# A hybrid trunk layer on one core: another order of the steps of the head, with the constants' transposes and the first modulation rows ahead of the token tiles

## The chip, the cores and the metric

The program runs on one core of one Trainium2 chip. The metric is the device time of one execution in microseconds. Several runs are made, and their median counts.

## The reference, cut to what matters

Two groups of tokens, 128 of a prompt (group 0) and 512 of a sample (group 1), pass one trunk layer with shared weights. Five tiles of 128 tokens make the 640 columns of everything that follows. The change lies in what comes ahead of the first projection:

```python
xs = x_sample + grid_sincos(T, D_MODEL)                       # the sample alone gets a position
mod = silu(cond) @ ada_w + ada_b                              # 6 vectors of 1024 for each group
sh1, sc1, gt1, sh2, sc2, gt2 = [mod[:, i] for i in range(6)]
h = rms_norm(x, norm_g[0]) * (1 + sc1) + sh1
z = h @ w_in                                                  # then the four mixers
...
x = x + gt1 * rms_norm(y, norm_g[1])                          # then the gated ConvFFN
```

## The kernel before

Five programs, one for each engine, are written out by hand and joined by semaphores. A list PLAN names steps, and each engine goes through the list and does its part of every step, so the list is the order of work on TensorE, ScalarE, VectorE alike. HEAD_STEPS (L61) is its first part. GpSimd and the sync engine's queue (SP) have orders of their own, which do not follow the list.

The steps of the head, with the lines that do them:

- **pos**: TensorE spreads the position rows into PAIR[2] and PAIR[3] (L1724), and ScalarE copies them out to POSR (L928, semaphore pos_made). GpSimd adds POSR and POSC to tiles 1 to 4 (L747, L748, semaphore x_pos).
- **xs n**: ScalarE squares tile n with a sum (L937) and takes the root (L940); VectorE makes the reciprocal (L1285) and the normalised tile XN (L1288, semaphore x_normed). XN has two buffers, so VectorE writes the one of tile n only after the transposes of tile n-2.
- **xt n**: TensorE transposes XN in eight pieces (L1746) into one of the four PSUM pairs, and ScalarE copies the pair to Y (L945).
- **ad n**: TensorE multiplies SiLU(cond) with a block of four slices of ada_w (L1642, 8 matmuls in four bands of 32 rows; the trace has two records for each of these float32 matmuls), and VectorE copies the row out to MODROW (L1184). The slices are called units; ad 0 reads units 0 to 3, ad 2 reads 4 to 7, ad 1 reads 8 to 11, ad 3 reads 12 to 15. They lie in AREA (the names WLOA, HALL and GATE), each with a load of its own and a semaphore area_in.
- **rows n**: TensorE turns MODROW into columns (L1651), VectorE adds the bias and writes MODC (L1167), after rows 2 and rows 3 also AMOD (L1158). The constants must be there for it.
- **consts**: nine transposes of norm gains, biases, FFN taps and gMLP weights (L1731 to L1736) into PAIR[3], and four copies by VectorE (L1293 to L1296).
- **mod n**: ScalarE and VectorE modulate four of the eight row blocks of Y and split them in a rounded part Hhi and a rest Hlo (L896, L915, L1487, L1512). mod 0 needs rows 0 and 2, mod 1 needs rows 1 and 3.
- **first n**: row block n of the first two projection tiles (L1684, 12 matmuls, semaphore h_lo).

Ahead of ad 2 each engine that splits weights also splits the first projection unit (L892 on ScalarE, L1149 on VectorE).

STEP_PAIR (L66) says which PSUM pair a step uses. A step waits until the pair's user before it has been copied out (wait_free), by counts that plan_pairs works out from the list. The SP queue loads, in this order: position rows and columns, units 0 and 1, tile 3, units 2 and 3, tile 4, the seven constants (L685), and then the other units, with projection units between them. Tiles 0 to 2 are loaded from ScalarE's queue.

Of the kernel before, what the change touches and what calls it, by code (L numbers as in the profile page):

```python
# [57 lines left out]

HEAD_STEPS = [("pos", 0), ("xs", 0), ("xs", 1), ("xt", 0), ("xs", 2), ("xt", 1), ("xs", 3), ("ad", 0), ("xs", 4),  # L61
              ("xt", 2), ("consts", 0), ("xt", 3), ("rows", 0), ("xt", 4), ("ad", 2), ("rows", 2), ("mod", 0), ("first", 0),
              ("ad", 1), ("first", 1), ("rows", 1), ("ad", 3), ("first", 2), ("rows", 3), ("first", 3), ("mod", 1),
              ("first", 4), ("first", 5), ("first", 6), ("first", 7)]
HEAD_UNITS = 16
STEP_PAIR = {("ad", 0): 0, ("rows", 0): 1, ("ad", 2): 0, ("rows", 2): 1, ("ad", 1): 2, ("rows", 1): 3, ("ad", 3): 2,  # L66
             ("rows", 3): 3, ("consts", 0): 3, ("xt", 0): 2, ("xt", 1): 3, ("xt", 2): 2, ("xt", 3): 2, ("xt", 4): 3,
             ("mx", 0): 2, ("mx", 1): 3, ("ct", 0): 2}
ROUNDS = [("pz", 0), ("cc", 0), ("cx", 0), ("cb", 0), ("pz", 1), ("cc", 1), ("cx", 1), ("cb", 1), ("o", 0), ("o", 1)]

# [143 lines left out]
def hybrid_trunk_layer(nc, x_prompt, x_sample, state_C, state_n, state_m, c, c_ctx, norm_g, ada_w, ada_b, w_in,  # L214
# [6 lines left out]
    USE = plan_pairs(LOOPS)  # L221
# [15 lines left out]
    with ExitStack() as ctx:  # L237
# [139 lines left out]
        PAIR = [ctx.enter_context(nc.psum_tensor(f"PAIR{i}", [P, 2 * 512], F32)) for i in range(4)]  # L377
# [11 lines left out]
        filled = [sem(f"filled{i}") for i in range(4)]  # L389
        drained = [sem(f"drained{i}") for i in range(4)]  # L390
        consts_in, later_in, pool_in = sem("consts_in"), sem("later_in"), sem("pool_in")
        pos_in, pos_again = sem("pos_in"), sem("pos_again")
        pos8_in, pos_full, pos_made = sem("pos8_in"), sem("pos_full"), sem("pos_made")
        x_in = [sem(f"x_in{i}") for i in range(TILES)]
        pool_made = sem("pool_made")
# [60 lines left out]
        def wait_free(eng, key):  # L456
            if USE[key][2]:
                eng.wait_ge(drained[USE[key][0]], USE[key][2])
            return PAIR[USE[key][0]]
# [52 lines left out]
        release, goal, n_ada, n_gate, n_chunk, pos = {}, {}, 0, 0, 0, 0  # L512
        for at_, (stage, s) in enumerate(ALL):
            key = s if stage == "" else (stage,) + (s or ())
            if stage == "up":
# [3 lines left out]
                pos = UP0 + 2 * FT  # L519
# [23 lines left out]
            pos = end  # L543

        for at_, (stage, s) in enumerate(ALL):
# [3 lines left out]
            n = UPTO[key]  # L549
# [574 lines left out]
        def _(dve):  # L1124
# [144 lines left out]
            def mix(s):  # L1269
                kind, n = s  # L1270
# [19 lines left out]
                elif kind == "consts":  # L1290

                    t = wait_filled(dve, s)
# [1 line left out]
                    dve.tensor_copy(BCOL[:, :], t[:, 44:92])  # L1294
                    dve.tensor_copy(FW[:, :, :], t[:, 92:92 + 3 * 44].rearrange("p (k n) -> p k n", k=3))
                    dve.tensor_copy(WST[:, :, :], t[:, 512:1024].rearrange("p (g n) -> p g n", g=4))\  # L1296
                        .then_inc(drained[USE[s][0]], 1)
                    wait_copied(dve, s)
                elif kind == "kt" and n == 0:

                    dve.wait_ge(pool_in, POOL_IN)
                    for d in range(2):
                        for h in range(HEADS):
                            o, j = DH * (h % 2), h // 2
                            last = dve.tensor_copy(CST[o:o + DH, d, j, NH * (h % 2) + DH:NH * (h % 2) + NH],
                                                   SCOL[o:o + DH, 40 + 2 * d + j:41 + 2 * d + j])
                    last.then_inc(n0_set, 1)
                elif kind == "v":
                    t = wait_filled(dve, s)
# [5 lines left out]
                    for b, g in enumerate(range(2 * n, min(2 * n + 2, TILES))):  # L1315
                        last = dve.tensor_tensor(
                            G2[:, g, :, :].rearrange("p k (d x) -> p d k x", d=2)[:, :, :, 0:HEADS],
                            t[:, 512 * b + DG:512 * b + DG + 16].rearrange("p (d k h) -> p d k h", d=2, k=2),
                            gb, ALU.add)
                    last.then_inc(drained[USE[s][0]], 1)  # L1320
                elif kind == "gf":

                    t = wait_filled(dve, s)
# [4 lines left out]
                elif kind == "mx":  # L1328
                    t = wait_filled(dve, s)
# [4 lines left out]
                elif kind == "gu":  # L1334
                    t = wait_filled(dve, s)
# [8 lines left out]
                elif kind == "ct":  # L1344
                    t = wait_filled(dve, s)
# [5 lines left out]
                elif kind == "prep":  # L1351
# [4 lines left out]
                    for h in range(HEADS):  # L1356
                        last = dve.scalar_tensor_tensor(out=XE[:, h, :], in0=XE[:, h, :],
                                                        scalar=COLS[:, g, 0, 32 * d + h:32 * d + h + 1],
                                                        in1=MASK[:, d, :], op0=ALU.add, op1=ALU.min)
# [14 lines left out]
                elif kind == "C":  # L1374
# [20 lines left out]
                    if (g, d) in UPD:  # L1395
                        t = 0 if d else P - 1
                        for h in range(HEADS):
# [4 lines left out]
                            if g == 0:  # L1402
                                dve.tensor_copy(CSO[r, d, j, :], upd[:, 0:DH])
                                last = dve.tensor_copy(NS[r, d, j:j + 1], upd[:, DH:NH])
                            else:
                                last = dve.scalar_tensor_tensor(out=CST[r, d, j, own], in0=CST[r, d, j, own],
                                                                scalar=WE[r, j, t:t + 1], in1=upd,
                                                                op0=ALU.mult, op1=ALU.add)
                        last.then_inc(c_read, 1)
                        dve.wait_ge(c_read, UPD.index((g, d)) + 1)  # L1410
                elif kind == "cx":

                    t = wait_filled(dve, s)
                    wait_copied(dve, ("cc", n))
                    for a, b, o in pieces(PC_, PS_):
                        last = dve.tensor_tensor(SA[:, 0, o:o + b - a], t[:, a:b], SA[:, 0, o:o + b - a], ALU.mult)
# [3 lines left out]
                elif kind == "cb":  # L1420
# [13 lines left out]
                    t = wait_filled(dve, s)  # L1434
                    dve.wait_ge(conv_done, n + 1)
                    y0 = 0
                    for a, b, o in pieces(0, PS_ - PC_):
                        last = dve.tensor_tensor(Y[:, 6 + n, y0:y0 + b - a], t[:, a:b], SBb[:, o:o + b - a], ALU.mult)
# [109 lines left out]
            for at_, s in enumerate(PLAN_OUT, len(PLAN)):  # L1548
# [13 lines left out]
                elif s[0] == "tr":  # L1562
                    g = s[1]
                    key = ("out",) + s
                    t = wait_filled(dve, key)
# [3 lines left out]
                    for k in range(KC // 2, KC):  # L1569
                        last = dve.tensor_scalar(HT2[:, g % 2, k, :], t[:, cols(k)], AMOD[:, 1, int(g > 0), k:k + 1],  # L1570
                                                 MODC[:, 24 + k, int(g > 0):int(g > 0) + 1], ALU.mult, ALU.add)
# [58 lines left out]
        def _(pe):  # L1630
# [78 lines left out]
            def mix(s):  # L1709
                kind, n = s  # L1710
                if kind == "ada":
                    modulation_rows(s, UPTO[s] - 4, 4)
                elif kind == "ad":
                    n = len(AD_BLOCKS[n])
# [5 lines left out]
                elif kind == "pos":  # L1720
                    pe.wait_ge(pool_made, 5)
                    pe.wait_ge(pos8_in, 16 * 4)
                    for g in range(4):
                        last = pe.matmul(PAIR[2 + g // 2][:, 512 * (g % 2):512 * (g % 2) + 512],  # L1724
                                         SELR[32 * g:32 * g + KC, :, :].rearrange("r h n -> r (h n)"),
                                         POS8[32 * g:32 * g + KC, :], start=True, stop=True)
                    last.then_inc(pos_full, 1)
                elif kind == "consts":
                    pe.wait_ge(consts_in, NCONST)
                    t = wait_free(pe, s)  # L1730
                    pe.transpose(t[:, 0:44], SMALL[:, :], IDENT[0:44, 0:44])  # L1731
                    pe.transpose(t[:, 44:92], BROWS[:, :], IDENT[0:48, 0:48])
                    for k in range(3):
                        pe.transpose(t[:, 92 + 44 * k:136 + 44 * k], FROWS[:, k, :], IDENT[0:44, 0:44])
                    for w in range(4):
                        last = pe.transpose(t[:, 512 + P * w:640 + P * w], WS[:, w, :], IDENT[:, :])  # L1736
                    last.then_inc(filled[USE[s][0]], 1)
                elif kind == "xt":
                    if n < 2:
                        pe.wait_ge(pos_made, n + 1)  # L1740
                    if n == 0:
                        pe.wait_ge(pool_made, 15)
                    pe.wait_ge(x_normed, n + 1)
                    t = wait_free(pe, s)
                    for k in range(KC):
                        last = pe.transpose(t[:, cols(k)], XN[:, n % 2, cols(k)], IDENT[:, :])  # L1746
# [3 lines left out]
                elif kind in FEATURE and kind != "q":  # L1750
                    u = UPTO[s] - 1
                    t = wait_free(pe, s)
                    wait_split(pe, u)
                    channel_tile(t, u % RING).then_inc(filled[USE[s][0]], 1)
                elif kind == "v":
                    u = UPTO[s] - 2
                    t = wait_free(pe, s)
                    wait_split(pe, u + 1)
                    for b, g in enumerate(range(2 * n, min(2 * n + 2, TILES))):
                        last = token_tile(t[:, 512 * b:512 * b + DG + 16], g, u, DG + 16)  # L1760
                    last.then_inc(filled[USE[s][0]], 1)
                elif kind == "gv":
                    u = UPTO[s] - 2
                    t = wait_free(pe, s)
                    wait_split(pe, u + 1)
                    for b, g in enumerate(range(0, 4) if n == 0 else [4]):
                        last = token_tile(t[:, DG * b:DG * b + DG], g, u, DG)
                    last.then_inc(filled[USE[s][0]], 1)
                elif kind in ("gi", "gf"):
# [3 lines left out]
                    t = wait_free(pe, s)  # L1773
                    for g in range(TILES):
                        last = pe.transpose(t[0:64, cols(g)], G2[:, g, int(kind == "gf"), :], IDENT[:, :])
                    last.then_inc(filled[USE[s][0]], 1)
                elif kind == "kt":
                    for i in range(2):
                        wait_copied(pe, ("k", i))
                    t = wait_free(pe, s)  # L1780
# [5 lines left out]
                elif kind == "mx":  # L1786
                    wait_copied(pe, ("gv", 0))
                    wait_copied(pe, ("gv", 1))
                    t = wait_free(pe, s)
# [6 lines left out]
                elif kind == "ct":  # L1796

                    pe.wait_ge(rows_ready, 1)
                    t = wait_free(pe, s)
# [53 lines left out]
                elif kind == "ht":  # L1853
                    pe.wait_ge(n_read, len(MUNITS))
                    t = wait_free(pe, s)
# [142 lines left out]
```

## Time and profile before

| What | us |
|---|---|
| median of 3 runs | 826.83 |
| lowest, highest | 826.55, 827.48 |
| the profiled execution, whole | 826.83 |
| its span in the profile | 825.0 |
| TensorE matmul busy | 765.9 |
| VectorE busy | 470.8 |
| ScalarE busy | 315.6 |
| GpSimd busy | 85.8 |

The span runs from the first instruction of the program to the last; 1.8 us lie around it. TensorE is busy in 93% of it. The page's chain that ended last gives 80% of its length to TensorE, 8% to VectorE and 3% each to ScalarE and DMA. The head, up to about 51 us, is the place where TensorE is not the engine that holds the others up: in the first 5 us it does nothing, and up to 35 us it waits again and again.

### The profile page before, as it was taken

What the parts mean: (1) busy time and instruction counts of PE and PEld (TensorE: products, weight loads), DVE (VectorE), ACT (ScalarE), POOL (GpSimd) and SP (SyncE); (2) the same over time, 40 slices, a digit from 0 to 9 for tenths busy, and PEclk for the clock granted to TensorE, in tenths of its full rate; (3) what the DMA queues carried; (4) which work ended last, traced back from release to release, by engine and by line L of the source; (5) the groups of instructions that cost most, each with busy time, mean ns of one, the idle gap of its engine ahead of it and who ended that gap; (6) DMA issues with size and microseconds to landing.
All of it is one profiled execution on the core that took longest, in us unless ns stands there. A gap on an engine that the chain in (4) does not pass through costs nothing.

```text
span 825.0 us, 12596 instructions
## 1 busy us (share of the span) xinstructions
PE 765.9 (93%) x4754; PEld 692.8 (84%) x4754; DVE 470.8 (57%) x743; ACT 315.6 (38%) x520; POOL 85.8 (10%) x125
## 2 busy tenths in 40 slices
PE   4799999979977998799999999999999999999996
PEld 2489898868866686599999999999999987878785
DVE  2651455755645559765564655555555656756754
ACT  5541422111112247753444335343433333326442
POOL 7600023121200261200000000000000000000000
PEclk9899999989988999899999999999999999999998
DMA  9953108464435854442222222213131235533561
GB/s 301 352 139 106 52 18 240 120 174 134 154 127 204 249 172 130 130 123 77 77 76 76 74 79 76 76 51 102 52 101 51 95 109 169 187 129 124 200 220 68
DMA packets 99534, 107.21 MB, mean 130 GB/s; under 512 B 7000, under 2 KB 79864, under 8 KB 99368
## 3 DMA queue, kind: packets, MB, share of 16 engines
q1 hardware_dynamic: 94007, 94.79, 37.1%
q0 software_dynamic: 3632, 10.20, 4.2%
q10 hardware_dynamic: 1856, 1.71, 0.7%
q8 instruction: 24, 0.39, 0.2%
q14 instruction: 15, 0.11, 0.0%
HBM read 103.89 MB, written 2.80 MB: 129 GB/s over the span
## 4 chain that ended last, share of the span: by engine, by line
PE 80%; DVE 8%; issue 4%; DMA 3%; ACT 3%; POOL 1%; SPq 0%; DVEq 0%; ACTq 0%; POOLq 0%
PE PAIR L1695 48%; PE PAIR L1886 22%; PE PAIR L1705 4%; DMA RAW<-in_w_in_dram 3%; PE PAIR L1684 2%; ACT WHI L892 1%; PE PAIR L1642 1%; DVE T L1538 1%; DVE WLO L1149 1%; DMA POSC<-in_pos_col_dram 1%; DVE X L1546 1%; PE PAIR L1659 1%; PE PAIR L1651 1%; ACT JUNK L1049 1%; DVE ASLO L1500 0%
## 5 line engine op out<-in xcount | busy, mean ns | idle before, releaser
L1695 PE MATMUL PAIR<-Hhi,WHI 128*128 128x320 f32 x928 | 220.5, 316 | 21.8 <-DVE MODROW L1184 14.3
L1695 PE MATMUL PAIR<-Hlo,WHI 128*128 128x320 f32 x928 | 217.7, 314 | 0.0
L1695 PE MATMUL PAIR<-Hhi,WLO 128*128 128x320 f32 x928 | 217.7, 313 | 0.0
L1695 PEld LDWEIGHTS PAIR<-Hhi,WHI 128*128 128x128 f32 x928 | 159.3, 192 | 25.0 <-DVE MODROW L1184 15.2
L1695 PEld LDWEIGHTS PAIR<-Hlo,WHI 128*128 128x128 f32 x928 | 159.6, 192 | 0.0
L1695 PEld LDWEIGHTS PAIR<-Hhi,WLO 128*128 128x128 f32 x928 | 159.2, 192 | 0.0
L1149 DVE TENSOR_TENSOR WLO<-RAW,WHI 128x1024 fp32r<-128x1024 f32 (+1 forms) x80 | 99.1, 1243 | 67.7 <-ACT WHI L892 57.9
L892 ACT ACTIVATE WHI<-RAW 128x1024 fp32r<-128x1024 f32 (+1 forms) x80 | 83.4, 1047 | 32.2 <-DMA RAW<-in_w_in_dram 27.6
L1886 PE MATMUL PAIR<-WHI,ASHI 128*128 128x512 f32 x282 | 90.2, 401 | 5.0 <-DVE ASLO L1500 3.5
L1100 ACT ACTIVATE UP<-PAIR 128x128 f32<-128x128 f32 x132 | 36.5, 350 | 139.8 <-PE PAIR L1695 139.8
L1886 PE MATMUL PAIR<-WHI,ASLO 128*128 128x512 f32 x282 | 88.9, 396 | 0.0
L1886 PE MATMUL PAIR<-WLO,ASHI 128*128 128x512 f32 x282 | 88.8, 396 | 0.0
L1603 DVE SCALAR_TENSOR_TENSOR CV<-UP,FW,CV 128x642 f32<-128x642 f32 x88 | 78.1, 888 | 12.0 <-DVE CV L1599 1.5
L1599 DVE TENSOR_SCALAR CV<-UP,FW 128x642 f32<-128x642 f32 x44 | 24.4, 555 | 90.4 <-ACT UP L1100 89.4
L1886 PEld LDWEIGHTS PAIR<-WHI,ASHI 128*128 128x128 f32 x282 | 53.1, 190 | 19.6 <-issue 7.5
L1886 PEld LDWEIGHTS PAIR<-WLO,ASHI 128*128 128x128 f32 x282 | 53.3, 189 | 12.7
L1886 PEld LDWEIGHTS PAIR<-WHI,ASLO 128*128 128x128 f32 x282 | 53.3, 189 | 12.6
L1591 DVE TENSOR_TENSOR WLO<-RAW,WHI 128x1024 fp32r<-128x1024 f32 x44 | 53.8, 1222 | 13.9 <-ACT WHI L1094 13.8
L1035 ACT ACTIVATE ASHI<-ACTF 128x256 fp32r<-128x256 f32 (+1 forms) x41 | 19.1, 467 | 79.9 <-PE PAIR L1886 79.9
L1094 ACT ACTIVATE WHI<-RAW 128x1024 fp32r<-128x1024 f32 x44 | 46.7, 1062 | 0.1
L779 POOL DMA_DIRECT2D BG<-in_norm_g_dram x4 | 2.4, 590 | 371.8 <-DVE GATE L1223 371.8
L1500 DVE TENSOR_TENSOR ASLO<-ACTF,ASHI 128x256 fp32r<-128x256 f32 (+1 forms) x41 | 19.9, 487 | 30.9 <-ACT ASHI L1035 30.8
(243 smaller groups left out, 786.1 us busy)
## 6 DMA issues: line engine op xcount, KB each, us to landing
RAW<-in_ffn_up_dram SPq DMA_DIRECT2D x44, 512.0 KB, 3.7
RAW<-in_ffn_down_dram SPq DMA_DIRECT2D x44, 512.0 KB, 4.1
RAW<-in_ada_w_dram SPq DMA_DIRECT2D x32, 512.0 KB, 4.2
RAW<-in_w_in_dram SPq DMA_DIRECT2D x20, 512.0 KB, 4.9
RAW<-in_w_out_dram SPq DMA_DIRECT2D x16, 512.0 KB, 4.7
HALL<-in_ada_w_dram SPq DMA_DIRECT2D x10, 512.0 KB, 10.3
out_dram<-X SPq DMA_DIRECT2D x5, 512.0 KB, 5.6
WLOA<-in_ada_w_dram SPq DMA_DIRECT2D x4, 512.0 KB, 8.4
```

Of the source, the lines that this page charges most:

```text
L892: act.activation(WHI[:, u % RING, 0:width(u)], raw_at(u, width(u)), ACT.Copy)\
L1035: act.activation(chunk_hi(m, 0, w), src, ACT.Copy).then_inc(act_hi, 1)
L1094: act.activation(WHI[:, u % RING, 0:D], RAW[:, u % RING, 0:D], ACT.Copy).then_inc(hi_split, 1)
L1100: last = act.activation(UP[:, q, r, o:o + b - a], PAIR[pair][:, a:b], ACT.Copy)
L1149: dve.tensor_tensor(WLO[:, u % RING, 0:w], raw_at(u, w), WHI[:, u % RING, 0:w].bitcast(F32), ALU.subtract).then_inc(lo_split, 1)
L1500: dve.tensor_tensor(chunk_lo(m, 0, w), src, chunk_hi(m, 0, w).bitcast(F32), ALU.subtract)\
L1591: dve.tensor_tensor(WLO[:, u % RING, 0:D], RAW[:, u % RING, 0:D], WHI[:, u % RING, 0:D].bitcast(F32), ALU.subtract).then_inc(lo_split, 1)
L1599: dve.tensor_scalar(CV[:, q, r, :], UP[:, q, r, 0:AW], FW[:, 0, bass.ds(f, 1)], None, ALU.mult)\
L1603: dve.scalar_tensor_tensor(out=CV[:, q, r, :], in0=UP[:, q, r, k:k + AW], scalar=FW[:, k, bass.ds(f, 1)], in1=CV[:, q, r, :], op0=ALU.mult ...
L1695: last = pe.matmul(t[:, 512 * half:512 * half + HALF], w[:, n_or_slot, cols(k)], h[:, k, HALF * half:HALF * half + HALF], start=(k == 0 an ...
L1705: last = pe.matmul(out, h[:, k, cols(g)], wt[:, slot, w * (k % 4):w * (k % 4) + w], start=(k == 0 and n == 0), stop=(k == KC - 1 and n == 2))
L1886: last = pe.matmul(t[:, c0:c0 + 512], a(m, o, o + P), w[:, u % RING, c0:c0 + 512], start=(k == 0 and n == 0), stop=(k == last_k and n == 2))
```

## The change

Only the head's list, two entries of STEP_PAIR and the waits that go with them are other than before. The constants step names PAIR[3] and its semaphores directly, and TensorE's waits for GpSimd's tables and for both halves of the position rows move from the first two xt steps to it. Tile 3 now uses PAIR[3] and tile 4 PAIR[2].

```diff
-HEAD_STEPS = [("pos", 0), ("xs", 0), ("xs", 1), ("xt", 0), ("xs", 2), ("xt", 1), ("xs", 3), ("ad", 0), ("xs", 4),
-              ("xt", 2), ("consts", 0), ("xt", 3), ("rows", 0), ("xt", 4), ("ad", 2), ("rows", 2), ("mod", 0), ("first", 0),
-              ("ad", 1), ("first", 1), ("rows", 1), ("ad", 3), ("first", 2), ("rows", 3), ("first", 3), ("mod", 1),
+HEAD_STEPS = [("pos", 0), ("xs", 0), ("xs", 1), ("ad", 0), ("consts", 0), ("xt", 0), ("xs", 2), ("rows", 0), ("xt", 1),
+              ("xs", 3), ("xt", 2), ("xs", 4), ("xt", 3), ("xt", 4), ("ad", 2), ("rows", 2), ("mod", 0), ("first", 0),
+              ("first", 1), ("ad", 1), ("first", 2), ("rows", 1), ("first", 3), ("ad", 3), ("rows", 3), ("mod", 1),
...
-             ("rows", 3): 3, ("consts", 0): 3, ("xt", 0): 2, ("xt", 1): 3, ("xt", 2): 2, ("xt", 3): 2, ("xt", 4): 3,
+             ("rows", 3): 3, ("consts", 0): 3, ("xt", 0): 2, ("xt", 1): 3, ("xt", 2): 2, ("xt", 3): 3, ("xt", 4): 2,
...
                 elif kind == "consts":
+                    pe.wait_ge(pool_made, 15)
+                    pe.wait_ge(pos_made, 2)
                     pe.wait_ge(consts_in, NCONST)
-                    t = wait_free(pe, s)
+                    t = PAIR[3]
...
                 elif kind == "xt":
-                    if n < 2:
-                        pe.wait_ge(pos_made, n + 1)
-                    if n == 0:
-                        pe.wait_ge(pool_made, 15)
                     pe.wait_ge(x_normed, n + 1)
```

TensorE, from its first instruction up to the second modulation block, before: L1746 with XN are token tiles (eight transposes each), L1642 are ad steps, L1731 to L1736 the constants, L1651 the rows.

```order
L1724 MATMUL PAIR<-POS_112,SELR 128x512 x4
L1746 MATMUL PAIR<-IDENT,XN 128x128 x16
L1642 MATMUL PAIR<-WLOA,COND 32x512 x4
L1642 MATMUL PAIR<-HALL,COND 32x512 x4
L1746 MATMUL PAIR<-IDENT,XN 128x128 x8
L1731 MATMUL PAIR<-IDENT,SMALL 128x44
L1732 MATMUL PAIR<-IDENT,BROWS 128x48
L1734 MATMUL PAIR<-IDENT,FROWS 128x44 x3
L1736 MATMUL PAIR<-IDENT,WS 128x128 x4
L1746 MATMUL PAIR<-IDENT,XN 128x128 x8
L1651 MATMUL PAIR<-SEL,MODROW 128x2 x4
L1746 MATMUL PAIR<-IDENT,XN 128x128 x8
```

The same stretch of TensorE after (the lines of the file have moved by two).

```order
L1724 MATMUL PAIR<-POS_112,SELR 128x512 x4
L1642 MATMUL PAIR<-WLOA,COND 32x512 x4
L1642 MATMUL PAIR<-HALL,COND 32x512 x4
L1733 MATMUL PAIR<-IDENT,SMALL 128x44
L1734 MATMUL PAIR<-IDENT,BROWS 128x48
L1736 MATMUL PAIR<-IDENT,FROWS 128x44 x3
L1738 MATMUL PAIR<-IDENT,WS 128x128 x4
L1744 MATMUL PAIR<-IDENT,XN 128x128 x8
L1651 MATMUL PAIR<-SEL,MODROW 128x2 x4
L1744 MATMUL PAIR<-IDENT,XN 128x128 x32
```

The two token tiles that stood first now stand behind ad 0 and the constants, one tile follows the constants, and the other four follow rows 0.

ScalarE, from the third square to the last copy of a token tile: L937 is a square, L940 its root, L945 a copy of a tile out of PSUM. One piece of the difference.

```order
 L937 ACTIVATE JUNK,STAT<-XSB 128x1024
 L940 ACTIVATE STAT<-STAT,EPSC 128x1
+L945 ACTIVATE Y<-PAIR 128x8x128
 L937 ACTIVATE JUNK,STAT<-XS_113 128x1024
 L940 ACTIVATE STAT<-STAT,EPSC 128x1
-L945 ACTIVATE Y<-PAIR 128x8x128 x3
+L945 ACTIVATE Y<-PAIR 128x8x128 x2
```

The copy of tile 2 moves ahead of the square of tile 4.

TensorE again, from rows 1 to the row blocks behind the last ad step (L1684 are the first n, GATE is read by ad 3). One piece of the difference.

```order
 L1684 MATMUL PAIR<-Hhi,WLO 128x320 x2
 L1651 MATMUL PAIR<-SEL,MODROW 128x2 x4
+L1684 MATMUL PAIR<-Hhi,WHI 128x320 x2
+L1684 MATMUL PAIR<-Hlo,WHI 128x320 x2
+L1684 MATMUL PAIR<-Hhi,WLO 128x320 x2
+L1684 MATMUL PAIR<-Hhi,WHI 128x320 x2
+L1684 MATMUL PAIR<-Hlo,WHI 128x320 x2
+L1684 MATMUL PAIR<-Hhi,WLO 128x320 x2
 L1642 MATMUL PAIR<-HALL,COND 32x512 x4
 L1642 MATMUL PAIR<-GATE,COND 32x512 x4
```

Row block 3 comes ahead of ad 3, where before row block 2 stood between ad 3 and rows 3 and row block 3 behind rows 3; rows 3 now follows ad 3 at once, with nothing behind it that does not need mod 1.

## Rows read from the trace of the kernel before

**Rows 1.** The page's first line.
```profile
span 825.0 us, 12596 instructions
```

**Rows 2.** Chain of waits in time order, 0 to 60 us: start, us, what.
```profile
20.30 1.24 POOL XS L748
...
26.92 1.02 ACT Y L945
...
30.06 0.69 DVE MODROW L1184
...
30.80 1.07 PE PAIR L1651 x8
...
35.24 3.52 PE PAIR L1684 x12
...
45.21 1.95 PE PAIR L1684 x12
47.16 0.80 PE PAIR L1651 x8
...
51.34 7.30 PE PAIR L1684 x48
```

**Rows 3.** Timeline, 0 to 20 us: start, us, engine, line, operation, idle before.
```profile
13.50 1.94 PE L1746 MATMUL PAIR<-IDENT,XN 128*128 128x128 f32 x8 [6.26 <-DVE XN L1288]
...
15.48 1.03 ACT L945 ACTIVATE Y<-PAIR 128x1024 f32<-128x1024 f32 x1 [1.16 <-PE PAIR L1746]
...
16.40 1.05 ACT L937 ACTIVATE JUNK<-XSB 128x1024 bf16<-128x1024 f32 x1
```

**Rows 4.** Timeline, 20 to 45 us.
```profile
19.98 1.80 PE L1642 MATMUL PAIR<-HALL,COND 128*32 128x512 f32 x8
...
21.57 1.06 ACT L937 ACTIVATE JUNK<-XS 128x1024 bf16<-128x1024 f32 x1 [0.80 <-POOL XS L748]
...
22.74 0.25 PE L1731 MATMUL PAIR<-IDENT,SMALL 44*128 44x44 f32 x1
...
22.95 1.00 ACT L945 ACTIVATE Y<-PAIR 128x1024 f32<-128x1024 f32 x1
...
23.17 0.66 PE L1736 MATMUL PAIR<-IDENT,WS 128*128 128x128 f32 x4
...
23.34 0.95 DVE L1288 TENSOR_SCALAR XN<-XS,STAT 128x1024 f32<-128x1024 f32 x1
...
24.10 1.06 PE L1746 MATMUL PAIR<-IDENT,XN 128*128 128x128 f32 x8 [0.27 <-ACT Y L945]
...
26.81 1.92 PE L1642 MATMUL PAIR<-HALL,COND 128*32 128x512 f32 x16
```

**Rows 5.** Tile HALL's load issued at 5.9 us, unit 3.
```profile
L649 SPq DMA_DIRECT2D HALL<-in_ada_w_dram x1: 477/477/477, 5.9 to 5.9; - x1
...
DMA to landing us min/median/max: 10.9/10.9/10.9
```

**Rows 6.** Tile XS's load, the last one issued ahead of the constants.
```profile
L674 SPq DMA_DIRECT2D XS<-in_x_sample_dram x1: 588/588/588, 6.4 to 6.4; - x1
...
DMA to landing us min/median/max: 12.2/12.2/12.2
```

**Rows 7.** Tile HALL's load, the first one issued behind the constants.
```profile
L649 SPq DMA_DIRECT2D HALL<-in_ada_w_dram x1: 2472/2472/2472, 11.0 to 11.0; - x1
...
DMA to landing us min/median/max: 10.6/10.6/10.6
```

**Rows 8.** Windows: stretch, length, then busy of PE, PEld, DVE, ACT, POOL, granted clock.
```profile
31.80:38.50 6.70, 3.32 (x13) 3.17 (x12) 5.22 (x11) 5.85 (x9) 3.13 (x6) 0.50 1.06 356
```

**Rows 9.** Chain of waits in time order, 0 to 825 us, two weight transfers.
```profile
159.94 13.12 DMA RAW<-in_w_in_dram
...
231.03 4.02 DMA RAW<-in_w_in_dram
```

More of the change, by code:

```diff
@@ L1296, in mix @@
                     dve.tensor_copy(WST[:, :, :], t[:, 512:1024].rearrange("p (g n) -> p g n", g=4))\
-                        .then_inc(drained[USE[s][0]], 1)
+                        .then_inc(drained[3], 1)
                     wait_copied(dve, s)
@@ L1736, in mix @@
                         last = pe.transpose(t[:, 512 + P * w:640 + P * w], WS[:, w, :], IDENT[:, :])
-                    last.then_inc(filled[USE[s][0]], 1)
+                    last.then_inc(filled[3], 1)
                 elif kind == "xt":
-                    if n < 2:
-                        pe.wait_ge(pos_made, n + 1)
-                    if n == 0:
-                        pe.wait_ge(pool_made, 15)
                     pe.wait_ge(x_normed, n + 1)
```

## Prediction

> **What bounds the kernel now.** I read the page first: the span is 825.0 us [rows 1], and the profiled execution took 826.83 us, which is also the median of the runs, so a sum in this trace carries over without a correction. Since the diff touches the head alone, I then read the chain of waits in order of time up to 60 us [rows 2]. What a reader is to see there are three stretches. Up to 21.5 us the chain lies on GpSimd, which adds positions to tiles 1 to 4 one after another and ends with tile 4 at 20.30 + 1.24 = 21.54. From there to 35.24 it is a relay between ScalarE, VectorE and TensorE: square and root of tile 4, its transposes, its copy out at 26.92, the split of the first weights, the row of ad 2 at 30.06, rows 2 at 30.80, and the modulation up to the first row block. From 35.24 TensorE is bound by its own queue until rows 3 ends at 47.16 + 0.80 = 47.96; then a second relay (bias, scale, Hhi, Hlo) leads to the row blocks of mod 1 at 51.34. From 51.34 on the chain is TensorE's for a long time, and the weights are loaded as ring slots come free, so nothing there waits for a fixed time: what the head loses goes into the end, and what it gains too. The timelines [rows 3, 4] give the price of each operation, and the landing of the loads [rows 5 to 7] says when the moved steps can begin at all.
>
> **The change, part by part.**
>
> First, ad 0 and the constants stand ahead of tile 0 on TensorE. Before, tile 0's transposes began at 13.50 and its copy at 15.48 [rows 3]. Now TensorE must first have unit 3, which lands at 5.9 + 10.9 = 16.8 [rows 5], and run its second half of ad 0 (1.80 [rows 4]), up to about 18.7. That is not the last wait: the constants' arrival isn't a row of its own. The load issued ahead of them lands at 6.4 + 12.2 = 18.6 [rows 6], the one behind them at 11.0 + 10.6 = 21.6 [rows 7]. I take the middle, 20.1, and keep both ends. The nine transposes of the constants took 22.74 to 23.17 + 0.66 = 23.83, so 1.1 us; there eight transposes of a tile took 1.06, where at 13.50 they took 1.94 [rows 3, 4]. TensorE will have been mostly idle up to 20, as it had been at 13.50, so I take the slow rate for both: about 1.5 and 1.9 us. Tile 0 is then ready for its copy at 20.1 + 1.5 + 1.9 = 23.5, against 15.48. Its bounds: 18.7 + 1.1 + 1.1 = 20.9 with an early landing and the fast rate, and 21.6 + 2.0 + 1.9 = 25.5.
>
> Second, what hangs on tile 0. XN has two buffers, and ScalarE works in the list's order: copy 0, square 2, copy 1, square 3, copy 2, square 4, copy 3, copy 4. GpSimd's additions, which set the pace before, are done at 21.54 and are no longer waited for. The pace is now ScalarE's: copy to square took 16.40 - 15.48 = 0.92, square to the next copy (with the root between) 22.95 - 21.57 = 1.38 [rows 3, 4], together 2.30 a tile. The square of tile 4 begins at 23.5 + 2 x 2.30 + 0.92 = 29.0, where before it began at 21.57. Behind it the new order is better. Before, tile 3 waited for a copy of its own pair (the 0.27 at 24.10) and the constants lay between, so the copy of tile 4 came 26.92 - 21.57 = 5.35 after the square. Now it comes after the normalisation, 23.34 + 0.95 - 21.57 = 2.72, and the tile's transposes, 1.06: 3.85 with hand-offs. So the copy of tile 4 begins at 32.9 instead of 26.92: 5.9 us late at the fast rate. The slow rate on tile 4 adds 1.94 - 1.06 = 0.9; on tile 1, behind rows 0, it makes ScalarE wait up to 1.2; on ad 2, which would then take twice 1.80 instead of the 1.92 of ad 2 at 26.81, about 0.5 is left uncovered. All of it together gives 8.5. I take **7.0**, one of these three and a bit. From the copy of tile 4 on, the relay (split, MODROW at 30.06, rows 2, Hlo) is as before, and the first row block moves from 35.24 to about 42.2. SP and GpSimd keep their orders, so no load is issued at another place in its queue. The edits to the pairs and to the waits for tables cost nothing by themselves: the tables and the position rows are long made when the constants arrive.
>
> Third, the order behind mod 0. The matmuls are the same, but two covers go. Before, row block 3 (the same twelve matmuls as the 1.95 at 45.21) ran behind rows 3 while the second relay went on; of the relay's 51.34 - 47.96 = 3.38 TensorE idled only 1.43 [rows 2]. Now row block 3 comes ahead of ad 3, and all 3.38 lie open: +1.95. And rows 3 now follows ad 3 directly, with VectorE's copy of MODROW between them, 0.69 and two hand-offs [rows 2], about 0.8, where row block 2 hid it. Sum **+2.8**. Row blocks 0 and 1 back to back cost nothing, since VectorE's Hlo for the next blocks was ready before. The loads of units 8 to 15 can't bind: they come seven us earlier in relation to the matmuls than before. The clock moves this term both ways: row block 0 took 3.52 at half the granted clock [rows 2, 8] and one at the full clock 1.95, so the term is 1.2 if the clock is up at once, and 4.7 if it stays down for one block more.
>
> Sum: 826.8 + 7.0 + 2.8 = **836.6 us**.
>
> **A rule against a row.** At 24.10 a tile's transposes ran at the fast rate, 1.06 us, some microseconds behind ad 0 [rows 4]. The Trainium skill (TensorE: Matmul & The Clock Gate, Part 4: PE-mode transpose) says that the full clock doesn't engage for transposes, as they don't count as busy in the same way. The row shows only that transposes may run at the full clock once other matmuls have raised it. By that rule the four tiles after rows 0 would all run slow, which is the first rival below.
>
> **The rivals.**
>
> *The whole stretch runs at half the clock.* In the new order TensorE has five tiles and nothing else between the constants and ad 2, with gaps of more than a microsecond. Each tile then takes 1.94, ad 2 3.6, and the relay up to row block 0 is 8.5 late; with 2.8 that is 838.1, and with one more slow row block 840.0. For it: the clock fell in the head before when TensorE idled between ad 2 and row block 0 [rows 8]. Against it: the tiles of before kept the fast rate over gaps of under a microsecond (0.27 at 24.10).
>
> *The constants don't hold TensorE.* If they land by 18.7, tile 0 is ready at 20.9, or 2.6 us earlier than I take it: 834.0. For it: they are small beside the 512 KB around them. Against: they were issued behind tile 4 on one queue, where loads take 10.6 to 12.2 us to land [rows 6, 7].
>
> *The head's delay is paid back later, and the kernel is faster.* At 159.94 a weight transfer holds the chain for 13.12 us, where another of its kind took 4.02 [rows 9]; it shares the queues with state writes from ScalarE's queue. If a later start parted the two, 9.1 us would come back. With the least delay of the sums above, 4.2 + 1.2 = 5.4 (constants early, clock up at once, tile 4 still at the slow rate), the kernel would take 823.1; the point is a delay of under 9.1. Against it: both the transfer and the writes are released by the same steps of the mixer, so they move together.
>
> *The gain that the order offers.* Tile 3 no longer shares a pair with tile 2, and ad 0 no longer stands ahead of tile 2. That would bring the copy of tile 4 1.5 us forward (5.35 - 3.85) if tile 0 were ready by 21.57 - 5.52 = 16.05. Unit 3 alone lands at 16.8, so it can't be; and the 2.8 us would still be owed.
>
> **How the numbers follow.** Forecast, 835 to 838: 0.60. Half clock throughout, 838 to 841: 0.20. Constants early, 832.5 to 835: 0.14. Paid back in the mixer and faster: 0.02. Paid back in part, so that no change shows: 0.01. Slower than 841: 0.03. A measurement of this kernel can tell about 0.2%, 1.7 us, from no change. The range, 832.8 to 840.6, takes in the forecast and most of its two neighbours. Faster 0.02, same 0.01, slower 0.97.
>
> **What would show each step.** The changed trace should have TensorE idle after ad 0 until about 20, tile 0's transposes at 21 to 23, its copy near 23.5; ScalarE going from square to square in 2.3 us; the square of tile 4 near 29; the copy of tile 4 near 33 to 34; the first row block near 42; at the end of the head rows 3 with 0.8 us of idle time ahead of it and 3.4 behind. From there to the end every stage should be as long as before. The prediction is wrong if tile 0's copy stands before 21, if the stretch from the first row block to the fifth is no longer than 16.1 us, or if the chain behind 60 us is shorter than before by more than one or two us.

## The result, and the profile after

The changed kernel takes 839.16 us (median; 838.38 to 841.19), the kernel before in the same comparison 826.69 us. By these medians it is 12.5 us slower. The ratio rests on more executions, ten of the changed kernel between 838.38 and 843.31 with a median of 840.4. It is 1.0164, with a 95% interval from 1.0144 to 1.0184: slower by 13.6 us, 11.9 to 15.2. The profiled execution took 838.58 us, one of the shortest; its span is 836.8, so 11.8 us more than in [rows 1]. The profile accounts for these 11.8, and not for the 1.8 that the ratio has on top.

The chain of waits of the changed kernel in time order, from the head up to the second pair of projection tiles (start, us, what):

```profile
9.62 10.38 DMA WS<-in_gmlp_ws_dram
...
20.86 1.04 PE PAIR L1738 x4
...
26.95 1.02 ACT Y L945
...
34.73 1.02 ACT Y L945
...
37.88 0.69 DVE MODROW L1184
...
43.05 5.50 PE PAIR L1684 x24
...
55.01 1.93 PE PAIR L1642 x16
...
56.96 0.70 DVE MODROW L1184
...
57.70 1.07 PE PAIR L1651 x8
...
62.14 9.64 PE PAIR L1684 x48
71.79 14.27 PE PAIR L1695 x96
```

Against [rows 2] the first thing to see is what the chain starts from: no longer GpSimd's additions, but the load of WS, the last constant, which lands at 20.00. From there the copy of tile 4 comes at 34.73 instead of 26.92, MODROW of ad 2 at 37.88 instead of 30.06, the first row block at 43.05 instead of 35.24. That is **+7.8**, and every step of the relay behind tile 4 is as long as before. The second thing is the distance to the fifth row block: 62.14 - 43.05 = 19.09, where it was 16.10, so **+3.0**. VectorE's copy at 56.96 and rows 3 at 57.70 now lie bare on the chain, and nothing runs on TensorE between 58.77 and 62.14. The third is the last L1684 row: 48 matmuls take 9.64 us, where [rows 2] has 7.30 for the same 48, **+2.3**.

Windows of the changed kernel (stretch, length, busy time of PE, PEld, DVE, ACT and POOL, granted clock, DMA share, GB/s):

```profile
20.00:29.20 9.20, 8.75 (x41) 7.90 (x41) 2.11 (x7) 4.57 (x8) 8.20 (x17) 1.00 1.10 350
...
55.00:60.50 5.50, 2.92 (x25) 1.33 (x24) 1.89 (x6) 1.20 (x3) 0.00 (x0) 1.00 0.00 0
60.60:67.30 6.70, 5.16 (x19) 5.16 (x20) 5.86 (x8) 5.50 (x8) 0.00 (x0) 0.50 0.01 4
```

The trace puts the third loss down to this: TensorE idled behind ad 3 and behind rows 3, the granted clock fell to half (1.2 GHz) near 60.5, and row blocks 4 to 7 began under it. The first row needs care. It shows a clock of 1.00, but TensorE was at half speed in it, as its timeline says (start, us, what, number of matmuls, and what was waited for):

```profile
21.70 1.91 PE L1744 MATMUL PAIR<-IDENT,XN 128*128 128x128 f32 x8
...
27.17 1.97 PE L1744 MATMUL PAIR<-IDENT,XN 128*128 128x128 f32 x8 [0.26 <-DVE XN L1288]
...
30.45 1.97 PE L1744 MATMUL PAIR<-IDENT,XN 128*128 128x128 f32 x8 [1.30 <-DVE XN L1288]
...
32.73 1.97 PE L1744 MATMUL PAIR<-IDENT,XN 128*128 128x128 f32 x8 [0.31 <-DVE XN L1288]
```

The rows are those of tiles 0, 2, 3 and 4. All five tiles (tile 1 with 1.95) run at the slow rate of the tile at 13.50 [rows 3], none at the 1.06 of 24.10 [rows 4]. So the durations, and not the clock column, are read for this stretch.

ScalarE, which copies the tiles out, shows what the slow rate cost it:

```profile
23.65 1.02 ACT L945 ACTIVATE Y<-PAIR 128x1024 f32<-128x1024 f32 x1 [9.14 <-PE PAIR L1744]
...
26.95 1.02 ACT L945 ACTIVATE Y<-PAIR 128x1024 f32<-128x1024 f32 x1 [0.92 <-PE PAIR L1744]
```

It got tile 0 at 23.65 and then stood still for 0.92 us until tile 1 was there.

Behind the head, the stretch from the second pair of projection tiles (L1695) to the first matmul of the output projection took 273.79 - 58.64 = 215.15 us before and 285.56 - 71.79 = 213.77 now, -1.4; the rest is 551.2 in both. The sum is 7.8 + 3.0 + 2.3 - 1.4 = 11.7. The rows of the kernel before for that stretch, from its chain:

```profile
58.64 14.27 PE PAIR L1695 x96
...
273.79 16.25 PE PAIR L1886 x69
```

and of the kernel after:

```profile
285.56 4.65 PE PAIR L1884 x19
```

### The profile page after: what moved, and what is told of

Read it like the earlier page. It is cut to its first block, busy times and chain, and to the rows that moved or that the text cites. A ratio compares the mean times of both kernels' runs of the same rounds, so it can differ in the third digit from the quotient of the medians.

```text
span 836.8 us, 12594 instructions
## 1 busy us (share of the span) xinstructions
PE 772.2 (92%) x4754; PEld 697.5 (83%) x4754; DVE 470.4 (56%) x743; ACT 315.6 (38%) x520; POOL 85.6 (10%) x125
## 4 chain that ended last, share of the span: by engine, by line
PE 82%; DVE 6%; DMA 5%; ACT 3%; issue 2%; SPq 1%; DVEq 0%; ACTq 0%
PE PAIR L1695 48%; PE PAIR L1884 23%; DMA RAW<-in_w_in_dram 4%; PE PAIR L1705 4%; PE PAIR L1684 2%; PE PAIR L1642 1%; DMA WS<-in_gmlp_ws_dram 1%; ACT WHI L892 1%; PE PAIR L1651 1%; DVE T L1538 1%; PE PAIR L1659 1%; PE PAIR L1744 1%; DVE WLO L1149 1%; DVE X L1546 1%; PE PAIR L1818 1%
## 5 line engine op out<-in xcount | busy, mean ns | idle before, releaser
L1695 PE MATMUL PAIR<-Hhi,WHI 128*128 128x320 f32 x928 | 219.7, 316 | 22.2 <-DVE MODROW L1184 14.7
L1695 PE MATMUL PAIR<-Hlo,WHI 128*128 128x320 f32 x928 | 217.4, 313 | 0.0
L1695 PE MATMUL PAIR<-Hhi,WLO 128*128 128x320 f32 x928 | 217.0, 313 | 0.0
L1695 PEld LDWEIGHTS PAIR<-Hhi,WHI 128*128 128x128 f32 x928 | 158.7, 192 | 25.4 <-DVE MODROW L1184 15.7
L1695 PEld LDWEIGHTS PAIR<-Hlo,WHI 128*128 128x128 f32 x928 | 158.9, 191 | 0.0
L1695 PEld LDWEIGHTS PAIR<-Hhi,WLO 128*128 128x128 f32 x928 | 158.7, 191 | 0.0
L1591 DVE TENSOR_TENSOR WLO<-RAW,WHI 128x1024 fp32r<-128x1024 f32 x44 | 53.8, 1222 | 13.6 <-ACT WHI L1094 13.4
```

The costliest lines, as they stand in the source:

```text
L1591: dve.tensor_tensor(WLO[:, u % RING, 0:D], RAW[:, u % RING, 0:D], WHI[:, u % RING, 0:D].bitcast(F32), ALU.subtract).then_inc(lo_split, 1)
L1695: last = pe.matmul(t[:, 512 * half:512 * half + HALF], w[:, n_or_slot, cols(k)], h[:, k, HALF * half:HALF * half + HALF], start=(k == 0 an ...
```

## The experiments

The theory that the two traces leave is called A. It has three losses: a late front (what stands ahead of tile 0), an open relay behind rows 3, and the clock that this idle time takes down. It takes the mixer's 1.4 us for scatter. Below, "first" and "fifth" are the starts of row blocks 0 and 4.

**The new front alone.**

```diff
-              ("first", 1), ("ad", 1), ("first", 2), ("rows", 1), ("first", 3), ("ad", 3), ("rows", 3), ("mod", 1),
+              ("ad", 1), ("first", 1), ("rows", 1), ("ad", 3), ("first", 2), ("rows", 3), ("first", 3), ("mod", 1),
```

> The new front (ad 0 and the constants ahead of tile 0, the new pairs) with the old order behind mod 0. Theory A (the losses are three: a late front, the open relay behind rows 3, and the clock that falls in it): the first row block at 43.0 us as in the changed kernel, the fifth 16.1 us later (at most 1 us more, if two slow row blocks come again), the clock full behind it; 827 + 7.8 + 0 to 1 and up to 1.4 back in the mixer: 833.5 to 835.5. Rival B (the slow stretch at 60 to 67 us of the changed kernel comes from the late front): the four row blocks from the fifth on take 9.6 us instead of 7.3 here as well, and the time is 836 to 837.5.

Measured: ratio 1.0106 (1.0088 to 1.0124), 836.16 us. Its chain of waits:

```profile
43.17 3.57 PE PAIR L1684 x12
...
59.37 7.30 PE PAIR L1684 x48
```

First at 43.17, fifth 16.20 later, and the 48 matmuls take 7.30. The late front has no part in the second and third losses, and rival B falls. It falls by the trace: the median is 0.7 us above theory A's forecast and inside rival B's, the profiled execution (835.27) inside theory A's.

**The new order behind mod 0 alone.** The kernel before with the line that carries a minus above.

> The old front and pairs with the new order behind mod 0. Theory A: the first row block at 35.2 us as before, the fifth 18.9 to 19.1 us later (54.2), and the four row blocks from there on 9.6 us instead of 7.3, since 3.4 us of idle TensorE lie ahead of them: 827 + 3.0 + 2.3 = 832.3, less up to 1.4. Rival B: the row blocks take 7.3 us, 830.

Measured: ratio 1.0057 (1.0039 to 1.0075), 833.23 us. Its chain of waits:

```profile
35.09 6.29 PE PAIR L1684 x24
...
49.77 0.70 DVE MODROW L1184
...
50.52 1.07 PE PAIR L1651 x8
...
54.96 10.09 PE PAIR L1684 x48
```

First at 35.09, fifth 19.87 later (the first two row blocks took 6.29, more of them at half clock than in the changed kernel), and 10.09 for the 48. Both losses are there without the front. The ratios add up: 1.06% and 0.57% make 1.6%, as the changed kernel has.

**The filled relay.** The changed kernel with matmuls that compute nothing used, while TensorE waits for mod 1:

```diff
                 elif kind == "rows":
                     columns(s)
+                    if n == 3:
+                        for _ in range(13):
+                            pe.matmul(PAIR[2][:, 512:640], IDENT[:, :], IDENT[:, :], start=True, stop=True)
```

> The changed kernel with 13 matmuls of 128 columns (identity with identity, into a free part of PAIR[2]) behind rows 3, about 2.8 us at the full clock, while TensorE would wait for mod 1. They compute nothing that is used. Theory A (the idle time of the open relay takes the clock down): the four row blocks from the fifth on take 7.3 us instead of 9.6, the time falls by 2 to 2.4 us against the changed kernel, to 836.5. Rival F (the clock falls there for another reason, such as the late head): they take 9.6 us, and the time stays at 838.5 to 839.5 or rises.

TensorE's timeline of this kernel, and then two rows of its chain of waits:

```profile
59.37 3.15 PE L1722 MATMUL PAIR<-IDENT 128*128 128x128 f32 x26
```

```profile
62.90 7.30 PE PAIR L1684 x48
70.20 14.27 PE PAIR L1695 x96
```

With the idle time filled, 7.30 us instead of 9.64, and the next stage begins at 70.20 instead of 71.79. Theory A holds for this stretch: the idle time takes the clock down, and its price is 2.3 us. Of these, 1.6 are left at the start of the next stage, mostly since row blocks 0 and 1 took 6.07 us here instead of 5.50. As a time of the whole it did not show: 836.5 was forecast and 839.82 measured, with a ratio of 1.0139 (1.0103 to 1.0174), whose interval overlaps with the changed kernel's. The gain is of the size of the mixer's scatter (below), and the profiled execution had 217.1 us there.

**ad 0 alone ahead of tile 0.** The kernel before with one step moved:

```diff
-HEAD_STEPS = [("pos", 0), ("xs", 0), ("xs", 1), ("xt", 0), ("xs", 2), ("xt", 1), ("xs", 3), ("ad", 0), ("xs", 4),
+HEAD_STEPS = [("pos", 0), ("xs", 0), ("xs", 1), ("ad", 0), ("xt", 0), ("xs", 2), ("xt", 1), ("xs", 3), ("xs", 4),
```

> The kernel before with ad 0 alone moved ahead of tile 0 (pairs and constants as before). Theory A (the constants' arrival sets tile 0, not ad 0): tile 0's copy at about 20.8 instead of 23.65 in the changed kernel, the first row block at 39 to 40.5, 830.5 to 832.5. Rival C (ad 0 alone makes most of the loss): the first row block at 42 or later, 834 or more.

Measured: ratio 1.0089 (1.0059 to 1.0118), 834.88 us. Its chain of waits:

```profile
5.69 11.18 DMA HALL<-in_ada_w_dram
...
18.95 1.91 PE PAIR L1746 x8
...
20.88 1.02 ACT Y L945
...
27.69 1.04 PE PAIR L1736 x4
28.74 1.71 PE PAIR L1746 x8
30.44 1.50 PE PAIR L1651 x8
31.94 1.82 PE PAIR L1746 x8
...
42.13 0.90 PE PAIR L1684 x2
```

Tile 0's copy is at 20.88, as A said, but the first row block is at 42.13: rival C was right on it. From 25.04 on TensorE has no pause: tile 2, constants, tile 3, rows 0 and tile 4 follow one another at half clock up to 33.76. Tile 0 is 2.8 us ahead of the changed kernel, the first row block only 0.9. The trace lets this be read, though no run takes it apart: VectorE's normalisation ahead of tile 2 took 1.4 us instead of 0.8, the constants now stand in the middle of TensorE's row, at 1.7 us instead of 1.1, and the tiles take up to 1.97.

**The constants alone ahead of tile 0.** The changed kernel's code, with its pairs and waits, with ad 0 and the steps behind mod 0 at their old places, and with rows 0 behind tile 3.

> The kernel before with the constants alone moved ahead of tile 0 (with the changed kernel's pairs and waits); ad 0 stands behind tile 1 as before. Theory A: tile 0's copy at 23.5 as in the changed kernel, and then ad 0 (about 3.6 us) on TensorE in the middle of the tiles: the first row block at 42 to 44.5, 833.5 to 836.5. Rival C: the first row block at 38 or earlier, under 831.

Measured: ratio 1.0082 (1.0064 to 1.0100), 834.30 us, as theory A had it. The first row block is at 40.77, earlier than its 42 to 44.5 and later than rival C's 38. TensorE's timeline:

```profile
24.77 1.06 PE L1642 MATMUL PAIR<-WLOA,COND 128*32 128x512 f32 x8
...
26.89 1.09 PE L1744 MATMUL PAIR<-IDENT,XN 128*128 128x128 f32 x8 [0.20 <-DVE XN L1288]
29.14 1.09 PE L1744 MATMUL PAIR<-IDENT,XN 128*128 128x128 f32 x8 [1.15 <-DVE XN L1288]
```

Either step ahead of tile 0 makes most of the loss: 6.9 us (42.13 - 35.24) with ad 0, 5.5 us (40.77 - 35.24) with the constants, 7.8 us with both. They don't add up. My reading is that either one already makes tile 0 wait for a load, and the second only makes the wait longer; the 5.5 also has the new pairs in it, which by themselves gain (below). Here ad 0 runs between the tiles and takes 1.9 us instead of the 3.6 I had forecast, the clock is up, and the next two tiles take 1.09.

**Tile 0 by ordinary matmuls.**

```diff
-                        last = pe.transpose(t[:, cols(k)], XN[:, n % 2, cols(k)], IDENT[:, :])
+                        if n == 0:
+                            last = pe.matmul(t[:, cols(k)], XN[:, n % 2, cols(k)], IDENT[:, :], start=True, stop=True)
+                        else:
+                            last = pe.transpose(t[:, cols(k)], XN[:, n % 2, cols(k)], IDENT[:, :])
```

> The changed kernel with tile 0's eight transposes made by ordinary float32 matmuls with the identity, at the same place. Theory D (transposes, and the rows' matmuls of two columns, don't raise the clock, ordinary matmuls do): tile 0 takes about 3.4 us instead of 1.9, then the clock is up, and at least two of the tiles 2 to 4 take 1.1 us instead of 1.97; the first row block stands between 42.0 and 43.8. Rival E (the idle time around the tiles keeps the clock down): tiles 2 to 4 take 1.97 us as in the changed kernel, and the first row block stands at 44.4.

TensorE's timeline of this kernel:

```profile
21.35 2.84 PE L1745 MATMUL PAIR<-IDENT,XN 128*128 128x128 f32 x16
...
24.84 1.07 PE L1747 MATMUL PAIR<-IDENT,XN 128*128 128x128 f32 x8
27.75 1.09 PE L1747 MATMUL PAIR<-IDENT,XN 128*128 128x128 f32 x8 [1.84 <-DVE XN L1288]
30.00 1.97 PE L1747 MATMUL PAIR<-IDENT,XN 128*128 128x128 f32 x8 [1.15 <-DVE XN L1288]
```

Tiles 1 and 2 are fast, tile 3 is slow again, tile 4 took 1.59; the first row block stands at 42.33, 0.7 us earlier. The place of the row block is as theory D had it, but of tiles 2 to 4 only one took 1.1 us where D wanted two. A single execution (841.53 us) says nothing of the whole. And the filled relay, with the changed kernel's order up to there, speaks against D in its strict form. TensorE's timeline of the kernel with the filled relay:

```profile
21.88 1.91 PE L1747 MATMUL PAIR<-IDENT,XN 128*128 128x128 f32 x8
23.59 1.37 PE L1651 MATMUL PAIR<-SEL,MODROW 128*128 128x2 f32 x8
24.81 1.07 PE L1747 MATMUL PAIR<-IDENT,XN 128*128 128x128 f32 x8
```

Behind ad 0, 1.24 us of idle time, the constants, a tile's transposes and rows 0, as in the changed kernel, the clock came up, and tile 1 took 1.07. So I ran both kernels once more.

**The changed kernel again.** It is the same program.

> The changed kernel once more, for a second trace. Theory H (whether the clock comes up behind the constants depends on something outside the program's order, since the kernel with filling matmuls had tile 1 at 1.07 us and the changed kernel at 1.95 us in the same order): the tiles' times differ from the first trace in at least one tile; the first row block stands within 0.3 us of 43.1, since ScalarE and tile 4 carry the relay. Theory D (transposes never raise it): all five tiles take 1.9 to 2.0 us again. Time 838.5 to 841.

Measured: ratio 1.0131 (1.0093 to 1.0169), 840.21 us; TensorE's timeline, and then a row of its chain of waits:

```profile
30.62 1.10 PE L1744 MATMUL PAIR<-IDENT,XN 128*128 128x128 f32 x8 [1.31 <-DVE XN L1288]
32.90 1.97 PE L1744 MATMUL PAIR<-IDENT,XN 128*128 128x128 f32 x8 [1.18 <-DVE XN L1288]
```

```profile
62.09 9.41 PE PAIR L1684 x48
```

Tile 3 is fast this time, the other four slow, and the first row block is at 43.44, just outside the 0.3 us I had allowed. Theory H holds: in this stretch the rate differs from one execution to the next. What decides it stays open. A fast tile between slow ones saved nothing. The fifth row block comes 18.65 us after the first, and the 48 matmuls take 9.41, so the second and third losses are in this trace too. The third is the steadiest: in the four traces whose relay is open and not filled (the changed kernel twice, the new order behind mod 0, tile 0 by ordinary matmuls, with 9.88) the 48 matmuls take 9.4 to 10.1 us. In both traces of the kernel before, in those with the old order behind mod 0 and in the filled one they take 7.30 or 7.31.

**The kernel before again.** It is the same program, in one execution.

> The kernel before once more, for a second trace. If the 1.4 us that the mixer gave back in the changed kernel is scatter, the mixer (second projection tile to the first output matmul, 215.2 us in the first trace) differs by a microsecond or more here too; if it is an effect of the change, it is 215.2 within 0.3 us, and that of the changed kernel 213.9 again. The head up to the fifth row block is 51.3 within 0.3 us.

Its chain of waits:

```profile
53.61 7.30 PE PAIR L1684 x48
...
60.91 14.26 PE PAIR L1695 x96
...
277.94 2.10 PE PAIR L1886 x8
```

The mixer took 277.94 - 60.91 = 217.0 us, 1.9 more than in the first trace of the same program. The 1.4 us that the changed kernel gave back are within this scatter, so they can't be counted as an effect of the change. They can't be ruled out as one either: the changed kernel's second trace has 285.68 - 71.50 = 214.2, again below both traces of the kernel before. Against an effect speaks the filled kernel, with the same order and 217.1. The head was not as steady as I had written: the first row block came at 36.15 instead of 35.24, and the fifth at 53.61 instead of 51.34, since ad 1 also ran at half clock in part (3.2 us instead of 1.9). So the front's loss is 6.9 to 8.2 us, by the two traces of each kernel.

**Two attempts to gain.** First, the kernel before with tile 3 ahead of the constants, rows 0 behind tile 4, and pairs that no two neighbours share:

```diff
-              ("xt", 2), ("consts", 0), ("xt", 3), ("rows", 0), ("xt", 4), ("ad", 2), ("rows", 2), ("mod", 0), ("first", 0),
+              ("xt", 2), ("xt", 3), ("consts", 0), ("xt", 4), ("rows", 0), ("ad", 2), ("rows", 2), ("mod", 0), ("first", 0),
...
-             ("rows", 3): 3, ("consts", 0): 3, ("xt", 0): 2, ("xt", 1): 3, ("xt", 2): 2, ("xt", 3): 2, ("xt", 4): 3,
+             ("rows", 3): 3, ("consts", 0): 1, ("xt", 0): 2, ("xt", 1): 3, ("xt", 2): 2, ("xt", 3): 3, ("xt", 4): 2,
```

> The kernel before with tile 3 ahead of the constants, tile 3 on PAIR[3], tile 4 on PAIR[2] and the constants on PAIR[1]; ad 0 and the rest as before. Theory A (the loss comes from what stands ahead of tile 0, and the new pairs have a gain of their own, up to 1.5 us at the copy of tile 4): copy of tile 4 at 25.5 instead of 26.9, first row block at 33.8 to 34.2, time 825.3 (ratio 0.9983). Rival G (nothing to gain, since the split of the first weights or the loads of the later units come last): first row block at 35.2, ratio 1.000.

Measured: the copy of tile 4 is at 25.25, the first row block at 33.80, 1.4 us ahead of the 35.24 of the kernel before and 2.4 ahead of its second trace; ratio 0.9982 (0.9960 to 1.0004), not told from no change. Second, the same with row block 2 also behind rows 3:

```diff
-              ("ad", 1), ("first", 1), ("rows", 1), ("ad", 3), ("first", 2), ("rows", 3), ("first", 3), ("mod", 1),
+              ("ad", 1), ("first", 1), ("rows", 1), ("ad", 3), ("rows", 3), ("first", 2), ("first", 3), ("mod", 1),
```

> As the kernel with new pairs (tile 3 ahead of the constants), and row block 2 moved behind rows 3, so that two row blocks (3.7 us) run there while the relay of 3.4 us goes on. Theory A: rows 3 waits 0.8 us for VectorE's copy, but TensorE no longer idles 1.4 us behind it: the fifth row block 15.5 us after the first instead of 16.1, 0.6 us less than the kernel with the pairs alone, 824.7 (ratio 0.9976). Rival G: no difference to the kernel with the pairs alone, or slower, if ad 3 then waits for its last unit (landing at 41.8 us).

Measured: ratio 0.9982 (0.9964 to 1.0000). The last rows of its chain in the head:

```profile
44.26 0.70 DVE MODROW L1184
...
45.00 1.05 PE PAIR L1651 x8
46.06 10.71 PE PAIR L1684 x72
56.76 1.36 PE PAIR L1695 x8
```

Six row blocks run without a pause, and the next stage begins at 56.76, where it began at 58.64. In the profile it is the best order of all these, 1.9 us ahead of the first trace of the kernel before at this point, and 0.9 ahead of the kernel without the second step; as a time of the whole it is at the edge of what can be told, and no better than the one without the second step.

## Why the prediction was right or wrong

**Direction and range.** Slower was forecast, with 836.6 in a range from 832.8 to 840.6; the median is 839.16. The loss was forecast as 9.8 and is 11.8 in the profiled execution, 13.6 by the ratio. The time is not in the interval that had 0.60 (835 to 838) but in the next one, which had 0.20. That it stays inside the range is in part luck. Three terms were too small, by 0.8, 0.2 and 2.3 us, and the mixer's 1.4 us, which the sum did not have, took some of that off again. The median of all ten executions, 840.4, is just below the upper end.

**What TensorE waits for.** Right: the constants, not ad 0's weights, are the last load that TensorE waits for ahead of tile 0. I took 20.1 for their arrival between the neighbouring loads; the trace has 20.00. The copy of tile 0 was forecast at 23.5 and stood at 23.65. The square of tile 4 was forecast at 29.0 and stood at 30.15, as ScalarE had waited for tile 1.

**The front, 7.0.** The mechanism was right, the size too small: 7.8. The mis-sized part is the rate of TensorE. I took "one of these three and a bit" of the slow-rate terms, and all five tiles ran slow: tile 4's copy was 34.73 - 26.92 = 7.8 late, between the 5.9 for the fast rate and the 8.5 for all of it. Two of the three terms came nearly in full, about 1.0 at tile 1 and about 0.7 at tile 4. The third did not: ad 2, 2.9 us long, was done at 37.5, when VectorE was still splitting the first weights and could not yet copy the row. So the slow rate that the first rival named, which had 0.20, is what happened in the profiled execution. Its reason, gaps of more than a microsecond, does not fit: from 20.00 to 29.20 TensorE was busy for 8.75 of 9.20 us and slow all the same. What kept the clock down there stays open. The Trainium skill (TensorE: Matmul & The Clock Gate, Part 4: PE-mode transpose) says that the full clock doesn't engage for transposes. The changed kernel's trace agrees, with five tiles at 1.9 to 2.0 us; the filled relay and the second trace, with tiles at 1.07 and 1.10 in the same order, do not. Neither does the kernel before, with 1.06 at 24.10. Here the measurement makes it a tendency, not a rule.

**The order behind mod 0, 2.8.** Right within 0.2: both bare waits stand on the chain as forecast, and the kernel with this order alone has them too. What is over comes from rows 3 itself, which took 1.07 us where it had taken 0.80. One bound of this term is wrong: a row block at half clock instead of full costs 3.52 - 1.95 = 1.6, so the upper case is 4.4 by the same rows, and not 4.7.

**"From there to the end every stage should be as long as before."** This step failed. I had allowed for the clock at row blocks 0 and 1, and had not asked what the newly opened idle time does to the matmuls behind it. The cost is 2.3 us, shown by the filled relay, and the kernel with the new order behind mod 0 alone pays it as well. It is the largest part of what the sum missed.

**The rivals.** The constants-early rival gave 834.0, by taking 2.6 us off with tile 0. No run has it as it stands, but the kernel with ad 0 alone ahead speaks against its price: there tile 0 was 2.8 us earlier and the first row block only 0.9 us. The 9.1 us of the third rival were not paid back in the mixer: the weight transfer of 13.12 us [rows 9] is one of 12.73 at 173.27 in the changed kernel's chain. The gain of the new order that I worked out as 1.5 us at the copy of tile 4 shows as 1.7 us there (25.25 against 26.92) and 1.4 us at the first row block, in the kernel with the new pairs and the old front; in the changed kernel it is covered by the loss ahead.

## What to carry to other kernels

In a list that all engines follow, a step that needs a late load can make everything behind it wait, also on engines that have no part in it: put it as late as its own user allows, behind the work whose data is there. When a reordering opens an idle stretch on TensorE, price not only the stretch but the clock of the matmuls that follow; here that added 2.3 us to the 3.0 of the stretch itself. A stage's gain of one or two microseconds is read from its own rows, since the whole scatters by as much, and from more than one trace, since the stage can scatter too.

## What the runs showed that was not expected

- Transposes don't keep a steady rate: the eight of tile 3 in the changed kernel took 1.97 us in one execution and 1.10 in another, behind the same work and behind about the same wait (1.30 and 1.31 us).
- Two ways of making tile 0 wait cost 6.9 and 5.5 us alone and 7.8 together.
- The granted clock column read 1.00 over 20.0 to 29.2 us, where every duration was that of half speed.
